# Ten row buffers instead of fourteen, and three kept gate pieces instead of one

### What is the reference?

```python
h = rmsnorm(x, g_mix[l])
proj = h @ w_in[l]                       # q/k/v of three mixers, and 3 x 1024 gate logits
y_a, y_b, y_c = dilated(proj), differential(proj), latent(proj)
mix = sum(sigmoid(gate_i) * (y_i @ w_branch_i[l]))
x = x + mix @ w_out[l]
h2 = rmsnorm(x, g_ffn[l])
idx, gate = product_key_top16(h2 @ w_peer_q[l], peer_sub_keys[l])   # 8 heads x 16 = 128 experts a token
act = gelu(einsum('tkd,td->tk', peer_u[l][idx], h2))
x = x + einsum('tk,tkd->td', gate * act, peer_v[l][idx])
```

### What was edited?

The ring has ten row buffers, and three pieces are kept for a layer's second tile: both halves of gate chunk 0, and the first half of gate chunk 1. Each piece is 512 rows of 512 floats.

```diff
-RING = 14
-
-KEPT = ((("gate", 0), 0),)
+RING = 10
+
+KEPT = ((("gate", 0), 0), (("gate", 0), 1), (("gate", 1), 0))
 W_SLOTS = 4 + len(KEPT)
 W_EXTRA = RING // 2
```

### What does the profiler show before the change?

How to read it: one execution, slowest core, us unless ns; L and a number is a source line. 1 busy time by engine, 2 the same in 40 slices (tenths; PEclk the granted TensorE clock), 3 DMA queues, 4 the chain that set the end, 5 groups by cost and what they waited for, 6 DMA issues and landing times.

```text
span 1810.9 us, 11185 instructions
## 1 busy us (share of the span) xinstructions
PE 1112.8 (61%) x2803; PEld 500.3 (28%) x2803; DVE 1445.3 (80%) x2804; ACT 249.5 (14%) x566; POOL 974.9 (54%) x1028
## 2 busy tenths in 40 slices
PE   8988873735767785662777866665668830005554
PEld 4444431322322332331332332233333210001111
DVE  1133999998879975788978992899889999997777
ACT  1230120111011101112011110211202100001010
POOL 0000536665547753555546772655546777777773
PEclk9989996867889898785899989887779975556787
DMA  9986999999999999999999999999999999999996
GB/s 332 347 269 189 342 403 366 406 407 409 401 408 410 409 403 402 409 406 408 406 404 399 400 386 404 408 408 405 408 404 391 388 410 409 409 410 410 409 410 280
DMA packets 220787, 700.98 MB, mean 387 GB/s; under 512 B 19777, under 2 KB 34321, under 8 KB 220723
## 3 DMA queue, kind: packets, MB, share of 16 engines
q0 software_dynamic: 147456, 536.94, 75.0%
q1 hardware_dynamic: 73267, 163.33, 24.6%
HBM read 698.87 MB, written 1.32 MB: 387 GB/s over the span
## 4 chain that ended last, share of the span: by engine, by line
DMA 38%; DVE 34%; PE 15%; issue 6%; POOL 5%; ACT 2%; SPq 0%; DVEq 0%; ACTq 0%
DMA rows<-peer_v,index 17%; DMA rows<-peer_u,index 15%; DVE acc L779 11%; DVE rows L769 11%; PE proj L1264 10%; DMA weights<-w_in 7%; POOL rows L557 5%; PE proj L1251 1%; DVE gates L1162 1%; DVE gates L1163 1%; DVE gates L1160 1%; DVE topi L1107 1%; PE proj L1243 1%; PE psT L1461 1%; DVE topi L1114 1%
## 5 line engine op out<-in xcount | busy, mean ns | idle before, releaser
L557 POOL DMA_INDIRECT rows<-peer_u,index x512 | 488.0, 953 | 527.7 <-DVE rows L769 265.6
L769 DVE SCALAR_TENSOR_TENSOR rows<-rows,acc 128x1024 f32<-128x1024 f32 x512 | 605.3, 1216 | 52.8 <-DMA rows<-peer_u,index 47.0
L557 POOL DMA_INDIRECT rows<-peer_v,index x512 | 486.7, 951 | 284.1 <-DVE acc L779 146.4
L779 DVE SCALAR_TENSOR_TENSOR acc<-rows,coef,acc 128x1024 f32<-128x1024 f32 x343 | 441.1, 1286 | 94.8 <-DMA rows<-peer_v,index 72.3
L1264 PE MATMUL proj<-weights,hT 128*128 128x512 f32 (+2 forms) x904 | 448.4, 651 | 68.7 <-DMA weights<-w_in 55.8
L1461 PE MATMUL psT<-rows,attention 128*128 128x512 f32 x322 | 198.6, 701 | 309.3 <-ACT attention L578 170.1
L1264 PEld LDWEIGHTS proj<-weights,hT 128*128 128x128 f32 x904 | 190.2, 218 | 298.8 <-issue 201.7
L1461 PE MATMUL psO<-rows,attention 128*128 128x512 f32 x322 | 183.9, 656 | 0.0
L1461 PEld LDWEIGHTS psT<-rows,attention 128*128 128x128 f32 x322 | 54.1, 204 | 447.8 <-DMA rows<-peer_v,index 270.9
L578 ACT ACTIVATE attention<-ident,coef 128x128 f32<-128x128 f32 x161 | 61.6, 399 | 340.4 <-PE psO L1461 336.0
L1394 PE MATMUL psT<-ident,attention 128*128 128x128 f32 x96 | 24.0, 358 | 127.2 <-DVE recip L1012 51.3
(11 more groups left out here) (167 smaller groups left out, 854.5 us busy)
## 6 DMA issues: line engine op xcount, KB each, us to landing
weights<-w_in SPq DMA_DIRECT2D x59, 1024.0 KB, 17.1
weights<-w_pq SPq DMA_DIRECT2D x15, 1024.0 KB, 15.8
weights<-w_in SPq DMA_DIRECT2D x18, 768.0 KB, 16.0
weights<-w_out SPq DMA_DIRECT2D x13, 1024.0 KB, 15.1
rows<-w_in SPq DMA_DIRECT2D x11, 1024.0 KB, 14.3
rows<-peer_u,index POOLq DMA_INDIRECT x512, 14.1
rows<-peer_v,index POOLq DMA_INDIRECT x512, 14.2
weights<-w_a SPq DMA_DIRECT2D x8, 768.0 KB, 9.9
```

Of the source, the lines that this page charges most:

```text
L557: pool.indirect_dma_start(rows[:, slot, :], None, (peer_u, peer_v)[phase], bass.IndirectOffsetOnAxis(ap=index[:, s % 2, k:k + 1], axis=0))\
L769: V.scalar_tensor_tensor(out=rows[:, slot, :], in0=rows[:, slot, :], scalar=1.0, in1=acc[:, :], op0=ALU.mult, op1=ALU.mult, accum_out=acts ...
L779: V.scalar_tensor_tensor(out=after, in0=rows[:, slot, :], scalar=coef[:, k:k + 1], in1=before, op0=ALU.mult, op1=ALU.add).then_inc(rows_us ...
```

### What were the times without the change?

| | before |
|---|---|
| time, median of 3 runs | 1815.55 us (1813.76 to 1816.88) |
| the profiled execution's own time | 1812.7 us |
| its span | 1810.9 us |
| DVE (VectorE) busy | 1445.3 us, 80% |
| PE (TensorE) busy | 1112.8 us, 61% |
| POOL (GpSimd) busy | 974.9 us, 54% |
| DMA | 700.98 MB, mean 387 GB/s |
| gathers (software queue) | 536.94 MB |
| weights and the rest (hardware queue) | 163.33 MB |
| chain that ended last | DMA 38%, DVE 34%, PE 15%, issue 6%, POOL 5%, ACT 2% |

### What was expected?

The prediction took DMA traffic to bound the kernel from about 200 us on. From 1815.5 us it took off 5.1 us saved in stage 3 and added 1.5 us for routing stretches: 1812 us, range 1801 to 1831 us.

### What happened to the run time?

The kernel now needs 1.1% more time.

| | before | after |
|---|---|---|
| time, median of 4 runs | 1814.65 us (1813.11 to 1816.88) | 1835.45 us (1833.01 to 1837.77) |
| ratio, with its 95% interval | 1 | 1.0109 [1.0096, 1.0122] |
| span of the profiled execution | 1810.9 us | 1833.9 us |
| DMA | 700.98 MB, mean 387 GB/s | 696.78 MB, mean 380 GB/s |
| DVE busy | 1445.3 us | 1449.7 us |

The account below looks back on a forecast made before the run.

Parts of the forecast that it names:

- The DMA traffic bounds the kernel from 200 us on: From about 200 us to the end, DMA traffic was taken as the limit, with slices near 405 to 410 GB/s.
- The two pieces saved in stage 3 bring 5.1 us, those in stage 1 nothing: Second tiles: in stage 3 DMA is full, so 5.1 us come off; in stage 1 DVE is full, so nothing.
- Ten buffers leave six or seven rows queued: Gather ring: with ten buffers, six or seven rows stay queued, so the tail should keep its 409 GB/s.
- 1.5 us for the stretches with routing: Three stages with routing, where DVE takes rows in bursts: fewer buffers cover less of a pause, 0.5 us lost each.
- three or four row times: Gather ring: consuming, issuing and the start of the transfer take three or four row times of 1.28 us.
- Two weight slots fewer count for nothing: Stage 1, ahead of the gathers: two weight slots fewer can be filled, out of slices at 189 to 269 GB/s; counted nothing.
- The strongest way to the other side: Four turns from DVE-limited to DMA-limited stretches: four rows fewer in store, 5.1 us each; with the saving, 1831 us.

### Why was the prediction wrong?

The prediction was 1812 us with a range of 1801 to 1831; measured were 1835.45 us against 1814.65, a ratio of 1.0109 [1.0096, 1.0122]. **The main cause is the ring of ten buffers by itself: with that one part of the change, and every weight load as before, the kernel took 1830.75 us, 16.5 us more than before.** The second cause, nearly as large, is a wait in the hand-over of the row buffers from weights to gathers (the hold), 13.4 us alone. Neither of the two takes the kernel past 1831 us by itself; together they do.

- *The DMA traffic bounds the kernel from 200 us on.* Right, and it is what makes both losses stick: when gathers stop, nothing gives the time back. With the gathers of the first stage held up by one added wait and nothing else changed, all later stages took as long as before within 0.5 us.
- *The two pieces saved in stage 3 bring 5.1 us, those in stage 1 nothing.* Right: with the two pieces left out of each second tile of the kernel before, and nothing else changed, it took 4.4 us less. In its trace stage 3 takes 4.8 us less and nothing is gained before it.
- *Ten buffers leave six or seven rows queued, so the short ring keeps the DMA full; 1.5 us for the stretches with routing.* This is the step that failed. It held for the tail, the sums of the last stage, where rows are taken one by one (409 GB/s, 167.0 against 166.9 us). Elsewhere DVE takes rows in bursts between routing and attention steps, and a row that has landed and waits for it holds its buffer. Such rows are missing in flight. In the trace with ten buffers, with gathers alone, the DMA moved 410 GB/s with seven in flight, 391 with five, 350 with four and 316 with three. With fourteen buffers it had five or fewer in flight for 30 us of about 860, with twelve for 105, with ten for 256 and with eight for 546; another start of the count moves these sizes (to 239 or 365 with ten), and not their order. In those moments of the trace with ten buffers, 3.9 of them on average held a landed row and 1.7 were free. I had reserved three or four row times for everything outside the queue, where for more than a quarter of the time five and more were needed. The term of 1.5 us measured 16.5.
- *Two weight slots fewer count for nothing.* This step failed too, by what the slots do to the gathers. The slots by themselves cost little: with five pairs instead of seven lent out, the kernel took 2.6 us more. But I didn't follow the slot assignment to its end. With the new constants the first half of `av` of the second tile lies in the third pair of row buffers, and the fifth gather waits 18.45 us until TensorE has used it. That wait, put into the kernel before, cost 13.4 us. Moving the piece out of the row buffers brought only 4.9 us back in the changed kernel, as TensorE then stood still for weights for 11.2 us between 186 and 240 us, instead of 4.1 us.
- *The strongest way to the other side: four rows fewer in store at four turns, 1831 us.* Its 20.5 us for the ring were near the 16.5 us, but by luck, for its law doesn't hold, and the 1831 us left out the hold. By that law twelve buffers would have cost about half of ten; they cost 2.2 us (1.0012 [1.0002, 1.0022]), and eight cost 41.3 us. Nor does the loss stand at four turns: with ten buffers alone every stretch before the tail takes 1.7 to 4.4 us longer. It grows with the time in which the bursts leave fewer than six gathers in flight.

What stays open: ring (16.5), hold (13.4), fewer slots (2.6) and saving (-4.4) sum to 28.1 us, and the change cost 20.8. Ring and hold do add up, 28.4 us measured together, so some 6 us are given back by something else (some 3 us, if the price of fewer slots, taken with other slots filled, doesn't apply). Against the kernel with ring and hold together, the trace of the changed kernel is 4.1 us shorter up to the end of the first dot products, and 2.8 us shorter in the dense part of stage 2 (225.8 us), where no piece is saved. A candidate is the two kept slots more: between the gates of a second tile and those of the next first tile they serve as plain slots. That is argued and not shown; no run separates it from a different overlap of weights and gathers in stage 1.

The Trainium skill, "DMA: Bandwidth & Descriptors", section "Anatomy of one DMA — SWDGE (gpsimd) path", gives a transfer issued by GpSimd a fixed part of about 2.0 us and its bytes at 436 GB/s. An estimate from that page is 3.2 us for 0.524 MB, by which three in flight would fill the DMA at 1.28 us a row. The shortest time from issue to landing in the trace with ten buffers is 4.1 us, and at three in flight the rate was 316 GB/s; the measurement decides, and in that trace the rate was full from six on.

### What carries over to other kernels?

Size a ring by what must be in flight for the full rate (here six gathers of 0.524 MB) plus the most that landed rows and the consumer's bursts hold at a time, and measure one size up and down: the cost has a bend, here 2.2, 16.5 and 41.3 us for two, four and six buffers fewer. When row buffers double as weight slots, print the last load of each pair after every change of a constant, for the queue that takes them over is in order, and one late piece stops all gathers behind it. Where the transfers are the limit, a pause of the stream early in the kernel is paid nearly in full at the end (here 14.1 us at the end of the first dot products, 13.4 us of the kernel's time).

### What did the runs show of the hardware?

- With gathers of 128 rows of 4 KB alone, and ten or eight buffers, the DMA moved 407 to 410 GB/s with six or more in flight. Five gave 391 to 400, four 350 to 361, three 316 to 329 GB/s. Counted from the end of the GpSimd instruction, five gave 402 GB/s or more.
- The time from issue to landing followed the ring: 14.1 us with fourteen buffers for the `u` rows, 12.0 with twelve, 10.9 with ten and 9.1 with eight. The shortest gather in the trace with ten took 4.1 us, so the larger part is queue.
